# Five weight tiles fetched during the recurrence, a gate product moved into it, and a search moved between dot products

## Chip, cores and metric

One Trainium2 chip, eight cores running the same program on their own 32 of 256 tokens. The metric is device time in microseconds (us) of the slowest core, lower is better. The engines are PE (matmul), DVE (vector), ACT (scalar), POOL (GpSimd) and SP, which here only issues transfers.

## What is computed

Two transformer blocks, one after the other, on 256 tokens of width 2048. Only the end of the second block is touched by the change:

```python
y_rwkv = (group_norm(y) * lnx_w + lnx_b + bonus) * g   # g = sigmoid(gl) @ g2
x = x + concat([y_rwkv, y_attn]) @ w_out
h2 = rmsnorm(x, norm2_w)
q = h2 @ w_pq                        # 8 heads x 2 halves x 128
s1, i1 = top_k(q[:, :, 0] . keys0, 16); s2, i2 = top_k(q[:, :, 1] . keys1, 16)
best, ci = top_k(s1[i] + s2[j], 16)  # 16 of 16384 experts for each head
act = gelu(h2 . u_tab[expert]) * softmax(best)
x = x + sum_k act_k * v_tab[expert_k]
out = rmsnorm(x, normf_w)
```

`y` comes from a recurrence over the 256 tokens (RWKV7, both directions), computed in chunks of 64 tokens.

## The kernel before

The first 1230 us are dense products with streamed weights; the change does not touch them but for the layout of two operands. Then come three stages.

**The recurrence** (about 1250 to 1439 us). Five slots are worked through in the order 0, 1, 3, 2, 4 (`ORDER`, counter g = 0 to 4). A slot has five levels l of 64x64 products (L1749), right-hand sides and results (L1802 to L1828). Work of other parts is set between the levels by hand, in `attention(g, l)` of each engine: PE does eight of the sixteen output tiles in g = 3 (`out_tile`, L1677), ACT issues the transfer of the gate weights in (3, 0) (L640). The operands `AQ` and `BG` hold [channel chunk, slot, version, token], so a slot is spread over 8 pieces; the gate weights go into the used pieces of slots 0 and 1 of `BG`.

**The tail** (1439 to 1523 us). y is normed on DVE, ACT and PE (L1295 to L1311); between, ACT issues the transfers of the sub-keys and two norm weights (L693 to L695) and PE multiplies the gate (L1840, 32 instructions). Then PE does output tiles 8 to 15, DVE norms the row (L1315 to L1327), PE does query tiles 16 to 31 (`query_tile`, also recorded at L1677). `tiles` are 1 MB each; SP issues all 32 (L443), into eight places (`TILES_HELD`), tile p when tile p - 8 is used: `sp.wait_ge(tile_mm, p - TILES_HELD + 1)`. Tiles 6 and 7 wait for the end of g = 2. After tile 25 PE gives the key scores of head 0, after tile 31 those of head 1. Each core has two of these head searches, each over 128 rows (four heads x 32 tokens). DVE searches head 0 and then head 1 (`choose(h)`, L1333 to L1361). Behind the tiles PE also spreads the normed row over the partitions (L1882) and ACT copies it to `hb` (L716).

**The gathers** (1501 to 1721 us). There are 32 experts for each row. POOL issues 64 indirect transfers of 1 MB (128 rows of 8 KB, L789): four of u_tab, four of v_tab, and so on, into six places (`GATHERS = 6`); transfer e waits until the dot product or the sum that read transfer e - 6 is done. The first 32 need head 0's choice, the others head 1's. DVE makes one dot product for each row of u (`hb` times the row, L1381), after four of them ACT the gelu, DVE the gate (L1384) and its spread (L1385), and PE sums the rows of v (L1889). The dot products come only when both searches and the softmax of both heads are done.

```python
choose(0)
choose(1)
...
for b in range(SLOTS // 4):
    for j in range(4 * b, 4 * b + 4):
        v.wait_ge(row_in[e % GATHERS], 16 * (e // GATHERS + 1))
        V.tensor_tensor_reduce(out=junk, in0=rows[:, e % GATHERS], in1=hb, ...)
```

Of the kernel before, what the change touches and what calls it, by code (L numbers as in the profile page):

```python
# [26 lines left out]
P = 128  # L27
# [48 lines left out]
TILES_HELD = 8  # L76

# [10 lines left out]
OWN_DVE = {step: n + 1 for n, step in enumerate(("copied", "gained", "turned", "mean", "rstd", "normed", "gate", "final", "final_mean", "out"))}  # L88
OWN_ACT = {step: n + 1 for n, step in enumerate(("squares", "root", "queries0", "turned0", "scores0", "queries1", "turned1", "scores1", "spread", "spread1", "spread2", "spread3", "gate", "final_squares", "final_root"))}
OWN_PE = {step: n + 1 for n, step in enumerate(("turned", "mean", "turned0", "scores0", "turned1", "scores1", "spread", "spread1", "spread2", "spread3", "final_mean"))}  # L90
AFTER_DVE = {step: n + 1 for n, step in enumerate(("means", "normed", "roped", "maxima", "probs", "bonus", "bonus_scaled"))}
# [14 lines left out]
def build(nc, A):  # L106
    V, S_, PE, G_ = nc.vector, nc.scalar, nc.tensor, nc.gpsimd
    with ExitStack() as ctx:
# [20 lines left out]
        tiles = [b[:, 2 * i * BLK:2 * (i + 1) * BLK] for b in (wring, hbuf, sring) for i in range(2)] + [xT[:, 0:2 * BLK], arena[:, 5120:5120 + 2 * BLK]]  # L129
# [61 lines left out]
        AQ = words(10752, 5120).rearrange("p (c k v t) -> p c k v t", c=8, k=SLOTS_RWKV, v=2)  # L191
        BG = words(15872, 5120).rearrange("p (c k v t) -> p c k v t", c=8, k=SLOTS_RWKV, v=2)
# [13 lines left out]
        BGt = words(29696, 1024, P)  # L206
# [17 lines left out]

        AQs, BGs = ([b[:, :, n].rearrange("p c v t -> p c (v t)") for n in range(SLOTS_RWKV)] for b in (AQ, BG))

# [9 lines left out]
        gate_w = BGs[0:2]  # L236
# [9 lines left out]
        htok, xg, hT = words(2048, 512), words(2560, 512), words(3072, 512, P)  # L246
        qtok, qT = words(3584, 512).rearrange("p (h n) -> p h n", h=2), words(1024, 512).rearrange("p (h l t) -> p h l t", h=2, l=2)

        skT = words(2048, 2048, P, buf=xT)
# [17 lines left out]
        f_sq, f_m, f_s, f_y, f_t = (words(13920 + i, 1) for i in range(5))  # L267
        g_sq, g_m, g_s, g_y, g_t = (words(13925 + i, 1) for i in range(5))
        xtok, normf, fin = words(13952, 512), words(14464, 512), words(14976, 512)
        norm2 = words(14976, 512)  # L270
# [90 lines left out]

        def tile_in(p):
            k, times = p % TILES_HELD, p // TILES_HELD + 1
            return slot_in[k], 16 * (times + (k < 4))

# [20 lines left out]
        def _(sp):  # L386
# [40 lines left out]
            for p in range(TILES):  # L427
                if p < 2:
                    for n in range(2 * p, 2 * p + 2):

                        sp.wait_ge(*raw_read(BLOCKS - RING + n))
                elif p < 6:

                    sp.wait_ge(blk_mm, BLOCKS)
                elif p < TILES_HELD:

                    if p == 6:
                        sp.wait_ge(bd_done, 3)
                    else:
                        sp.wait_ge(att_pe, AFTER_PE["mixed"])  # L440
                else:
                    sp.wait_ge(tile_mm, p - TILES_HELD + 1)
                sp.dma_start(tiles[p % TILES_HELD], A["w_tail"][p]).then_inc(tile_in(p)[0], 16)  # L443

# [3 lines left out]
        def _(act):  # L448
# [180 lines left out]
            def attention(g, l):  # L629
# [8 lines left out]
                if (g, l) == (3, 0):  # L638
                    for k in range(2):
                        act.dma_start(gate_w[k], A["gate_w"][:, 1024 * k:1024 * (k + 1)].rearrange("p (c n) -> p c n", n=P)).then_inc(lora_in, 16)  # L640
# [153 lines left out]
        def _(v):  # L794
# [580 lines left out]
            for b in range(SLOTS // 4):  # L1375
                for j in range(4 * b, 4 * b + 4):
                    e = 8 * b + j % 4
                    v.wait_ge(row_in[e % GATHERS], 16 * (e // GATHERS + 1))
                    if j:
                        v.wait_ge(dots_done, j)  # L1380
# [688 lines left out]
```

## Time and profile before

| what | value |
|---|---|
| median of 3 runs (lowest, highest) | 1725.69 us (1724.96, 1726.34) |
| the profiled execution: its time, its span | 1722.88 us, 1721.1 us (core 1, the slowest) |
| spans of the eight cores | 1705.3 to 1721.1 us |
| granted PE clock, mean of each core | 0.909 to 0.913 of full |
| PE, DVE, ACT, POOL busy | 86%, 53%, 39%, 10% of the span |
| read from HBM | 353 MB |

The busy shares are means over stages that differ: PE is at its limit until 1440 us, and 5 to 60% busy behind that, where the transfers run at 340 GB/s. So the stages are read one by one: windows of the span, the order of instructions in time, and the waits. In a line of the order in time, the figures are start and duration in us, and what stands in square brackets is the idle time of the engine ahead of it and who ended it.

### The profile page before, as it was taken

What the parts mean: (1) busy time and instruction counts of PE and PEld (TensorE: products, weight loads), DVE (VectorE), ACT (ScalarE), POOL (GpSimd) and SP (SyncE); (2) the same over time, 40 slices, a digit from 0 to 9 for tenths busy, and PEclk for the clock granted to TensorE, in tenths of its full rate; (3) what the DMA queues carried; (4) which work ended last, traced back from release to release, by engine and by line L of the source; (5) the groups of instructions that cost most, each with busy time, mean ns of one, the idle gap of its engine ahead of it and who ended that gap; (6) DMA issues with size and microseconds to landing.
All of it is one profiled execution on the core that took longest, in us unless ns stands there. A gap on an engine that the chain in (4) does not pass through costs nothing.

```text
span 1721.1 us, 34166 instructions; the slowest of 8 cores (1705.3 to 1721.1 us)
## 1 busy us (share of the span) xinstructions
PE 1477.4 (86%) x15070; PEld 1219.1 (71%) x15070; DVE 918.7 (53%) x1303; ACT 676.4 (39%) x965; POOL 176.1 (10%) x174
## 2 busy tenths in 40 slices
PE   7999999999999999999999998889978878523223
PEld 6888888888888888788888887666777766100000
DVE  5555786665565655445454556466655422253442
ACT  4444644455555555444444443454433333010000
POOL 0000001210000000000000000000035310032331
PEclk9999999999999999999999999899989898655555
DMA  7765556666666666566666667767630162979997
GB/s 221 245 199 175 172 160 182 200 195 207 199 205 198 203 203 202 177 198 202 203 200 204 198 203 215 241 231 247 200 108 2 53 220 100 339 264 338 343 335 276
DMA packets 85029, 355.65 MB, mean 207 GB/s; under 512 B 9232, under 2 KB 11664, under 8 KB 72336
## 3 DMA queue, kind: packets, MB, share of 16 engines
q1 hardware_dynamic: 71856, 277.40, 52.1%
q0 software_dynamic: 9216, 67.11, 11.3%
q10 hardware_dynamic: 3808, 8.93, 1.7%
q8 instruction: 119, 1.95, 0.4%
q14 instruction: 30, 0.25, 0.1%
HBM read 353.15 MB, written 0.26 MB: 205 GB/s over the span
## 4 chain that ended last, share of the span: by engine, by line
PE 75%; DMA 13%; DVE 6%; issue 2%; ACT 1%; another core or an unknown queue 1%; SPq 0%; POOL 0%; ACTq 0%; POOLq 0%; DVEq 0%
PE ps L1440 20%; PE ps L1441 20%; PE ps L1442 20%; DMA arena<-in_u_tab,arena 5%; PE ps L1749 4%; DMA arena<-in_v_tab,arena 4%; DMA arena<-in_w_narrow 2%; DMA wring<-in_w_tail 1%; DMA wring<-in_w_in 1%; PE ps L1677 1%; DVE arena L1381 1%; PE ps L1438 1%; DVE sring L806 1%; PE ps L1889 1%
## 5 line engine op out<-in xcount | busy, mean ns | idle before, releaser
L806 DVE TENSOR_TENSOR sring<-wring,sring 128x1024 bf16<-128x1024 f32 x418 | 511.5, 1227 | 495.5 <-ACT sring L454 494.9
L454 ACT ACTIVATE sring<-wring 128x1024 bf16<-128x1024 f32 x418 | 439.4, 1054 | 422.4 <-PE ps L1442 402.4
L1440 PE MATMUL ps<-hbuf,sring 128*128 128x256 bf16 x2064 | 565.3, 274 | 10.8 <-DVE aux L1141 9.5
L1441 PE MATMUL ps<-hbuf,sring 128*128 128x256 bf16 x2064 | 564.9, 274 | 0.0
L1442 PE MATMUL ps<-hbuf,sring 128*128 128x256 bf16 x2064 | 564.8, 274 | 0.0
L1440 PE MATMUL ps<-arena,sring 128*128 128x256 bf16 x1280 | 349.6, 273 | 4.0 <-DVE arena L966 4.0
L1441 PE MATMUL ps<-arena,sring 128*128 128x256 bf16 x1280 | 349.5, 273 | 0.0
L1442 PE MATMUL ps<-arena,sring 128*128 128x256 bf16 x1280 | 349.5, 273 | 0.0
L1440 PEld LDWEIGHTS ps<-hbuf,sring 128*128 128x128 bf16 x2064 | 202.7, 98 | 54.5 <-issue 17.9
L1441 PEld LDWEIGHTS ps<-hbuf,sring 128*128 128x128 bf16 x2064 | 202.8, 98 | 24.1
L1442 PEld LDWEIGHTS ps<-hbuf,sring 128*128 128x128 bf16 x2064 | 202.8, 98 | 24.1
L1889 PE MATMUL ps<-arena 128*32 128x512 f32 x256 | 59.8, 1036 | 138.9 <-DMA arena<-in_v_tab,arena 76.3
L1889 PEld LDWEIGHTS ps<-arena 128*32 128x32 f32 x256 | 7.1, 142 | 191.4 <-DVE arena L1385 130.7
L1440 PEld LDWEIGHTS ps<-arena,sring 128*128 128x128 bf16 x1280 | 125.5, 98 | 18.9 <-DVE arena L966 4.3
L1442 PEld LDWEIGHTS ps<-arena,sring 128*128 128x128 bf16 x1280 | 125.5, 98 | 14.8
L1441 PEld LDWEIGHTS ps<-arena,sring 128*128 128x128 bf16 x1280 | 125.5, 98 | 14.7
L1381 DVE CUSTOM_DVE_ANT_0 arena<-arena 128x2048 f32<-128x2048 f32 x32 | 73.3, 2292 | 99.9 <-DMA arena<-in_u_tab,arena 99.4
L1749 PE MATMUL ps<-arena 64*64 64x64 f32 x2400 | 85.1, 230 | 20.4 <-DVE arena L1257 9.7
L1749 PEld LDWEIGHTS ps<-arena 64*64 64x64 f32 x2400 | 80.5, 145 | 29.4 <-issue 18.1
L721 ACT ACTIVATE arena<-arena 128x4 f32<-128x4 f32 x8 | 1.7, 207 | 176.9 <-DVE arena L1381 176.9
L548 ACT ACTIVATE aux<-aux 128x256 f32<-128x256 f32 x64 | 26.7, 417 | 103.4 <-DVE aux L975 103.4
L748 POOL TENSOR_TENSOR aux<-xT 128x256 f32<-128x256 f32 x32 | 24.8, 776 | 379.0 <-DVE xT L836 379.0
(392 smaller groups left out, 1176.4 us busy)
## 6 DMA issues: line engine op xcount, KB each, us to landing
wring<-in_w_in SPq DMA_DIRECT2D x136, 512.0 KB, 4.5
wring<-in_mlp_in SPq DMA_DIRECT2D x128, 512.0 KB, 4.1
wring<-in_mlp_out SPq DMA_DIRECT2D x128, 512.0 KB, 4.2
arena<-in_w_narrow SPq DMA_DIRECT2D x36, 512.0 KB, 6.2
wring<-in_w_out SPq DMA_DIRECT2D x32, 512.0 KB, 4.1
wring<-in_w_tail SPq DMA_DIRECT2D x8, 1024.0 KB, 8.9
hbuf<-in_w_tail SPq DMA_DIRECT2D x8, 1024.0 KB, 12.8
sring<-in_w_tail SPq DMA_DIRECT2D x8, 1024.0 KB, 16.1
```

Source lines behind the costliest of these rows:

```text
L454: S_.activation(sv[:, n % RING, 0], wv[:, n % RING], ACT.Copy).then_inc(hi_done, 1)
L548: S_.activation(sqr[:, r], rl[:, r], ACT.Square)
L748: G_.tensor_tensor(n_sq[:, r], x3[:, 2 * i + r], x3[:, 2 * i + r], ALU.mult).then_inc(sq_chunk, 1)
L806: V.tensor_tensor(sv[:, n % RING, 1], wv[:, n % RING], sv[:, n % RING, 0], ALU.subtract).then_inc(lo_done, 1)
L1381: V.tensor_tensor_reduce(out=junk, in0=rows[:, e % GATHERS], in1=hb, scale=1.0, scalar=0.0, op0=ALU.mult, op1=ALU.add, accum_out=dots[:, j ...
L1438: ins = mm(out, wv[:, b % RING, k], h32[:, kt], start=first, stop=last)
L1440: mm(out, sv[:, b % RING, 0, k], hi(kt)[:, at], start=first, stop=False)
L1441: mm(out, sv[:, b % RING, 0, k], lo(kt)[:, at], start=False, stop=False)
L1442: ins = mm(out, sv[:, b % RING, 1, k], hi(kt)[:, at], start=False, stop=last)
L1677: ins = mm(ps[TO * q:TO * q + TO, bank, 0:tile.shape[-1]], lhs, tile[:, q], start=first, stop=last)
L1749: ins = mm(out[b:b + HD, (c % 4) * HD:(c % 4 + 1) * HD], lhs[b:b + HD], rhs[b:b + HD], start=True, stop=True)
L1889: ins = mm(ps[TO * q:TO * q + TO, 0, :], gelu_spread[:, j], rows[:, e % GATHERS, 512 * q:512 * q + 512], start=j == 0, stop=j == SLOTS - 1)
```

## The change

1. `AQ` and `BG` hold [slot, chunk, version, token]: a slot is one piece of 1024 words. When slots 0 and 1 are used, two tiles fit into each operand's pieces, and again for slots 2 and 3.
2. Five more places: tiles 16 to 20 get places of their own and are issued by SP during the recurrence: 16 and 17 behind g = 1, 18 and 19 behind g = 3, 20 into the gate weights' place. Tiles 21 to 31 go through the eight places. Tile 7 is issued ahead of tile 6, as soon as the attention is mixed in g = 2.
3. SP issues the gate weights (at the start of the recurrence), both norm weights and the sub-keys; ACT issues none of them.
4. PE multiplies the gate in g = 4, two chunks in each of levels 0 to 3; DVE folds it with lnx_w, lnx_b and the bonus in levels 0 and 3, so that behind the norm two operations are left of four.
5. The row is spread behind tiles 21 and 22.
6. The dot products begin behind head 0's search. Head 1's search is cut in three and set behind dot products 4, 5 and 6. The softmax is made for each head.

```diff
-        AQ = words(10752, 5120).rearrange("p (c k v t) -> p c k v t", c=8, k=SLOTS_RWKV, v=2)
+        AQ = words(10752, 5120).rearrange("p (k c v t) -> p c k v t", c=8, k=SLOTS_RWKV, v=2)
...
-            for p in range(TILES):
...
+            sp.wait_ge(blk_mm, BLOCKS)
+            for p in range(2, 6):
+                load_tile(p)
+            sp.wait_ge(prep_done, 3)
+            for k in range(2):
+                sp.dma_start(gate_w[k], A["gate_w"][:, 1024 * k:1024 * (k + 1)].rearrange("p (c n) -> p c n", n=P)).then_inc(lora_in, 16)
+            sp.wait_ge(r_ready, 4)
+            load_tile(KD)
+            load_tile(KD + 1)
+            sp.dma_start(norm2, A["norm2"]).then_inc(norm2_in, 16)
+            sp.dma_start(normf, A["normf"]).then_inc(normf_in, 16)
+            sp.wait_ge(att_pe, AFTER_PE["mixed"])
+            load_tile(7)
+            sp.wait_ge(bd_done, 3)
+            load_tile(6)
+            for p in range(TILES_HELD, KD):
+                sp.wait_ge(tile_mm, p - TILES_HELD + 1)
+                load_tile(p)
+            sp.wait_ge(ym_ready, 1)
+            load_tile(KD + 2)
+            load_tile(KD + 3)
+            sp.wait_ge(vt_ready, 10)
+            sp.dma_start(skT, A["subkeys"].rearrange("p (h n) -> p h n", n=P)).then_inc(sk_in, 16)
+            sp.wait_ge(att_pe, AFTER_PE["gate"])
+            load_tile(KD + 4)
+            for p in range(KD + TILES_BESIDE, TILES):
+                sp.wait_ge(tile_mm, tile_before(p) + 1)
+                load_tile(p)
...
             act.wait_ge(y_dve, 3)
-            act.dma_start(skT, A["subkeys"].rearrange("p (h n) -> p h n", n=P)).then_inc(sk_in, 16)
-            act.dma_start(norm2, A["norm2"]).then_inc(norm2_in, 16)
-            act.dma_start(normf, A["normf"]).then_inc(normf_in, 16)
             S_.activation(ysq, yr, ACT.Square).then_inc(y_act, 1)
...
+                if (g, l) == (4, 0):
+                    link(V.tensor_tensor(bonus_gate, bv, per_channel("lnx_b", 8, TO), ALU.add))
+                if (g, l) == (4, 3):
+                    v.wait_ge(att_pe, AFTER_PE["gate"])
+                    V.tensor_tensor(gain_gate, product, per_channel("lnx_w", 8, TO), ALU.mult)
+                    V.tensor_tensor(bonus_gate, bonus_gate, product, ALU.mult).then_inc(att_dve, 1)
...
-            link(V.tensor_tensor(yr, yr, per_channel("lnx_w", 8, TO), ALU.mult))
-            link(V.tensor_tensor(yr, yr, per_channel("lnx_b", 8, TO), ALU.add))
-            v.wait_ge(att_dve, AFTER_DVE["bonus_scaled"])
-            link(V.tensor_tensor(yr, yr, bv, ALU.add))
-            v.wait_ge(att_pe, AFTER_PE["gate"])
-            V.tensor_tensor(yo[:, 0:8], yr, ps[:, 7, 0:T].rearrange("p (c t) -> p c t", t=TO), ALU.mult).then_inc(yo_rwkv, 1)
+            link(V.tensor_tensor(yr, yr, gain_gate, ALU.mult))
+            V.tensor_tensor(yo[:, 0:8], yr, bonus_gate, ALU.add).then_inc(yo_rwkv, 1)
...
+                if g == 4 and l < 4:
+                    for c in (2 * l, 2 * l + 1):
+                        for k in range(2):
+                            ins = mm(ps[:, 7, c * TO:(c + 1) * TO], gate_w[k][:, c], go[:, k], start=k == 0, stop=k == 1)
...
             for p in range(KD, KD + HALF):
                 query_tile(p)
+                if p == KD + TILES_BESIDE:
+                    pe.wait_ge(own_dve, OWN_DVE["normed"])
+                    spread_tokens(0)
+                    spread_tokens(1)
+                if p == KD + TILES_BESIDE + 1:
+                    spread_tokens(2)
+                    spread_tokens(3)
...
-            choose(0)
-            choose(1)
...
             for b in range(SLOTS // 4):
                 for j in range(4 * b, 4 * b + 4):
+                    dot(j)
+                    if j == 2:
+                        gate_weights(0)
+                    if j == 4:
+                        best_keys(1)
+                    if j == 5:
+                        best_pairs(1)
+                    if j == 6:
+                        chosen_experts(1)
                 v.wait_ge(gelu_done, b + 1)
+                if b == 1:
+                    gate_exponents(1)
+                if b == 3:
+                    gate_weights(1)
```

`best_keys`, `best_pairs` and `chosen_experts` are the three parts of `choose`, with the same instructions.

## Rows read from the trace of the kernel before

**Rows 1.** Windows: us from start, length, busy us of each engine, PE clock, DMA share, GB/s

```profile
1454.50:1522.50 68.00, 35.98 (x350) 12.72 (x342) 19.68 (x78) 8.05 (x15) 5.80 (x6) 0.64 0.99 339
1522.50:1531.50 9.00, 0.00 (x0) 0.00 (x0) 8.21 (x12) 1.51 (x2) 4.19 (x2) 0.50 0.02 9
1531.50:1712.20 180.70, 57.85 (x248) 6.85 (x248) 70.66 (x76) 1.65 (x8) 54.62 (x57) 0.52 0.98 337
1712.20:1721.10 8.90, 2.52 (x10) 0.70 (x10) 2.08 (x6) 2.21 (x4) 0.00 (x0) 0.50 0.08 29
```

**Rows 2.** POOL in order of time: the first gather, the seventh, and one further on

```profile
1501.31 1.11 POOL L789 DMA_INDIRECT arena<-in_u_tab,arena  x1 [81.12 <-DVE arena L1361]
...
1527.04 2.98 POOL L789 DMA_INDIRECT arena<-in_v_tab,arena  x1 [18.58 <-DVE arena L1381]
...
1544.96 0.93 POOL L789 DMA_INDIRECT arena<-in_v_tab,arena  x1 [2.75 <-DVE arena L1381]
```

**Rows 3.** The page's costliest groups: the dot products

```profile
L1381 DVE CUSTOM_DVE_ANT_0 arena<-arena 128x2048 f32<-128x2048 f32 x32 | 73.3, 2292 | 99.9 <-DMA arena<-in_u_tab,arena 99.4
```

**Rows 4.** In order of time, 1461 to 1515 us: query tiles, head 0's search, row spread

```profile
1461.87 1.93 PE L1677 MATMUL ps<-wring,arena 128*32 128x256 f32 x32 [0.67 <-DVE arena L1322]
...
1469.28 1.94 PE L1677 MATMUL ps<-hbuf,arena 128*32 128x256 f32 x16 [2.77 <-DMA hbuf<-in_w_tail]
...
1487.90 1.93 PE L1677 MATMUL ps<-wring,arena 128*32 128x256 f32 x16 [0.54 <-DMA wring<-in_w_tail]
...
1491.17 0.49 DVE L1333 MAX8 arena<-arena 128x8 f32<-128x128 f32 x2 [27.95 <-ACT arena L713]
...
1500.24 0.17 DVE L1361 CAST arena<-arena 128x16 uint32<-128x16 f32 x1
...
1513.44 2.09 PE L1882 MATMUL ps<-arena,tail_cst 32*128 32x512 f32 x8
```

**Rows 5.** In order of time, 1440 to 1455 us: norm, gate product, output tiles

```profile
1440.42 0.35 ACTq L693 DMA_DIRECT2D xT<-in_subkeys  x1
...
1441.98 0.42 ACT L696 ACTIVATE arena<-arena 128x256 f32<-128x256 f32 x1 [5.60 <-issue]
...
1442.99 6.52 PE L1840 MATMUL ps<-arena 128*128 128x32 f32 x32
...
1445.54 0.43 DVE L1305 TENSOR_TENSOR arena<-arena 128x256 f32<-128x256 f32 x1
1446.00 0.43 DVE L1306 TENSOR_TENSOR arena<-arena,par 128x256 f32<-128x256 f32 x1
...
1449.62 0.42 DVE L1311 TENSOR_TENSOR arena<-arena,ps 128x256 f32<-128x256 f32 x1 [2.27 <-PE ps L1840]
...
1450.10 3.64 PE L1677 MATMUL ps<-wring,arena 128*32 128x512 f32 x16 [0.58 <-DVE arena L1311]
```

**Rows 6.** Windows of the recurrence (columns as in rows 1)

```profile
1248.00:1262.00 14.00, 11.68 (x206) 10.95 (x208) 8.33 (x15) 4.11 (x10) 10.47 (x9) 0.76 0.95 326
1262.00:1370.00 108.00, 89.03 (x2036) 82.56 (x2034) 58.53 (x92) 39.95 (x95) 39.85 (x24) 0.91 0.01 4
1372.00:1408.00 36.00, 28.61 (x642) 20.84 (x639) 4.54 (x11) 11.42 (x25) 1.27 (x1) 0.91 0.92 297
...
1417.00:1432.40 15.40, 14.94 (x464) 14.21 (x464) 4.89 (x12) 6.85 (x18) 1.43 (x2) 1.00 0.01 3
```

**Rows 7.** PE in order of time, recurrence: first and last of three long unexplained waits

```profile
1268.43 10.92 PE L1749 MATMUL ps<-arena 64*64 64x64 f32 x288 [3.22 <-issue]
...
1401.45 0.56 PE L1749 MATMUL ps<-arena 64*64 64x64 f32 x10 [3.16 <-issue]
```

**Rows 8.** The page's transfer queues: instructions (packets, MB, share)

```profile
q8 instruction: 119, 1.95, 0.4%
```

**Rows 9.** Windows of the tail, by PE clock (columns as in rows 1)

```profile
1453.20:1467.60 14.40, 9.46 (x106) 3.45 (x98) 3.10 (x8) 3.50 (x5) 0.00 (x0) 0.97 0.89 282
1467.60:1490.60 23.00, 14.92 (x130) 5.21 (x130) 0.00 (x0) 0.86 (x2) 0.00 (x0) 0.50 1.00 339
```

More of the change, by code:

```diff
@@ L205, in build @@
         RS = words(27648, 512, HD)
-        BGt = words(29696, 1024, P)
+        BGt = words(30208, 1024, P)
         UV = words(31232, 1024, P)
@@ L235, in build @@
         vtok2, PRo, PTo = words(1280, 512, P), words(5120, 1024, P), words(6144, 1024, P)
-        gate_w = BGs[0:2]
+        gate_w = [words(28160 + BLK * k, BLK, P) for k in range(2)]
         vo, bv = words(7168, 256, TO), words(7424, 256, TO)
@@ L266, in build @@
         dots, hidden = words(13856, 32), words(13888, 32)
[L267 to L270, printed above, removed]
+        f_sq, f_m, f_s, f_y, f_t = (words(1860 + i, 1, buf=aux) for i in range(5))
+        g_sq, g_m, g_s, g_y, g_t = (words(1865 + i, 1, buf=aux) for i in range(5))
+        xtok, fin = words(7168, 512), words(14976, 512)
+        norm2, normf = words(1024, 512, buf=aux), words(2048, 512, buf=aux)
         gelu_spread = words(15488, SLOTS * TO, TO)
@@ L705, in _, with gelu @@
             S_.preload_act_table(ACT.Copy)
-            act.wait_ge(own_dve, OWN_DVE["rstd"])
+            for q in range(4):
+                act.wait_ge(own_pe, OWN_PE["spread"] + q)
+                S_.activation(hb[:, 512 * q:512 * q + 512], ps[:, 2 + q % 2, :], ACT.Copy).then_inc(own_act, 1)
+            def gelu(b):
+                act.wait_ge(dots_done, 4 * b + 4)
+                S_.activation(hidden[:, 4 * b:4 * b + 4], dots[:, 4 * b:4 * b + 4], ACT.Gelu).then_inc(gelu_done, 1)
             for h in range(2):
@@ new lines, in _, with dot @@
+            best_keys(0)
+            best_pairs(0)
+            chosen_experts(0)
+            gate_exponents(0)
+            v.wait_ge(own_act, OWN_ACT["spread3"])
+            def dot(j):
+                e = 8 * (j // 4) + j % 4
+                v.wait_ge(row_in[e % GATHERS], 16 * (e // GATHERS + 1))
+                if j:
+                    v.wait_ge(dots_done, j)
+                V.tensor_tensor_reduce(out=junk, in0=rows[:, e % GATHERS], in1=hb, scale=1.0, scalar=0.0, op0=ALU.mult, op1=ALU.add,
+                                       accum_out=dots[:, j:j + 1]).then_inc(dots_done, 1)
@@ L1689, in query_tile @@
                 h, pair = p // HALF - 2, p % HALF
-                tile = tiles[p % TILES_HELD].rearrange("p (k q n) -> p k q n", k=2, q=4)
+                tile = tiles[tile_at(p)].rearrange("p (k q n) -> p k q n", k=2, q=4)
                 for k in range(2):
@@ L1879, in _ @@
             key_scores(1)
-            pe.wait_ge(own_dve, OWN_DVE["normed"])
-            for q in range(4):
-                mm(ps[:, 2 + q, :], same_token[TO * q:TO * q + TO], htok[TO * q:TO * q + TO], start=True, stop=True).then_inc(own_pe, 1)
             for j in range(SLOTS):
```

117 lines of the change are left out of this document (60 added, 57 removed).

## The prediction

> **What bounds the kernel now.** I read the page for the shares, then windows of the end of the span, then the order of instructions in time. Up to 1440 us PE sets the time. Behind that the transfers do. From 1454.5 to 1522.5 us they are 0.99 busy at 339 GB/s [rows 1]: 16 tiles and the first six gathers, 22 transfers of 1 MB, so 68.0 / 22 = 3.09 us each. From 1522.5 to 1531.5 us they stand still for 9.0 us. From 1531.5 to 1712.2 us they are 0.98 busy again: 58 gathers in 180.7 us, 3.115 us each. Then 8.9 us of last sums and norm follow [rows 1]. A dot product takes 2.29 us and DVE waits for rows of u_tab, 99.4 us in all [rows 3]: in the gather stage DVE has time to spare. So the reader is to see one stream: what is taken off it, or out of the hole in it, comes off the time.
>
> The hole: six gathers were issued from 1501.31 us on; no place came free before the first dot product was done, and that waited for both searches. The seventh was issued at 1527.04 us, and that issue took 2.98 us where later ones take 0.93 [rows 2]. The bytes flowed 4.5 us after its start.
>
> **The parts of the change.** I call the start of the first output tile behind the recurrence S, 1450.10 us before [rows 5].
>
> *Five tiles beside the recurrence.* The transfers are 0.01 busy from 1262 to 1370 us and from 1417 us on [rows 6], so there is room. The stream behind S holds 11 tiles instead of 16: 5 x 3.10 = **-15.5 us**. (3.10 is also what PE's waits show: tile 19 at 1469.28 us, tile 25 at 1487.90 us [rows 4].)
>
> *ACT issues nothing behind the norm.* The first issue began at 1440.42 us, the square at 1441.98 us [rows 5]: -1.56 us, and all behind it moves along.
>
> *Two operations for four, and no gate product.* From L1305's end at 1445.97 us to L1311's end at 1450.04 us were 4.07 us [rows 5]; two operations at the pitch of 0.46 us (L1305 to L1306) are 0.92: -3.15 us. Together **-4.7 us**.
>
> *The gate product in g = 4.* 32 instructions took 6.52 us [rows 5], with PE at half clock (the two output tiles behind took 3.64 us, two query tiles as large 1.93 us at 1461.87 us [rows 4, 5]). In g = 4 PE is at full clock and 14.94 of 15.40 us busy [rows 6], so nothing covers it: 6.52 / 2 = **+3.3 us**. Bounds 0 and 6.5. DVE's three new operations (0.43 each) lie in time that it has, as PE sets that stage; without that cover they would cost 1.3.
>
> *Transfers beside PE.* The recurrence now gets 6.5 MB more (five tiles, sub-keys 1, norm weights 0.5): 20 us more of busy transfers, while the gate weights' 1 MB only moves to an earlier busy stretch. PE has three waits of over 3 us for nothing that the profile names, 3.2 us the first and the last [rows 7]. They end at 1268, 1393 and 1401 us, inside or behind the two stretches (50 us) where transfers are 0.92 to 0.95 busy [rows 6]. Three in 50 us would be 1.2 in 20 us. I take one: **+3.2 us**; bounds 0 and three, 9.6. The Trainium skill (Runtime: NRT & Kernel Launch, "Instruction fetch mechanics") says that an engine refills its instructions in 16 KiB blocks by its own DMA queue, and that the cost is mostly hidden; the queue's row, 119 packets and 1.95 MB, is 16.4 KB a packet [rows 8], so the block size agrees, and the waits look like such fetches queued behind data. By that rule this term is 0 and the sum 3.2 us lower.
>
> *The operands' layout.* The same elements, in runs of at least 64 words as before, for DVE and PE. I take 0; the work over all slots is done ahead of the last levels of the dense product or beside it. Bounds -0.5 and +0.5.
>
> *SP's order.* SP waits in order, so everything behind a wait is late with it. The waits for g = 1, g = 3, and g = 4 stand where SP had nothing to issue; tiles 8 to 15 are issued as before. 0. The last, tile 20, goes out some 20 us ahead of S and takes about 10 to land; if late, it holds up PE by its remainder.
>
> *Row spread and waits in PE.* 2.09 us at half clock [rows 4], now among tiles that are already there; with two waits for ACT's copies under 2 us, counted below.
>
> *When the gathers begin.* PE needs, from S: output tiles, 8.9 us as before (1450.10 to 1458.96), norm and turning 2.9 (to 1461.87), ten query tiles at 0.97, spread, turn and waits 2, scores and copy 1.2: S + 24.5 us for head 0's search; the landing of tile 25, now fifth in the stream, would allow it no earlier than S + 24 (before it was tenth, 37.8 us behind S; less 5 x 3.1 is 22.3, plus its product and scores). The search until the first issue takes 1501.31 - 1491.17 = 10.14 us [rows 2, 4], then 2.5 us to the first bytes (4.5 as above, less the 2.0 by which that issue was long). So bytes at S + 37.1 if PE is at full clock. PE, though, now stands idle just ahead of S where it had the gate product, and may do the output tiles at half clock for longer: 0 to 4.8 us more (each tile 1.82 instead of 0.97, two were slow before); I take 2.0, giving S + 39.1. The tiles' own transfers end at S + 4.4 + 11 x 3.09 = S + 38.4. The hole is then 0.7 us instead of 9.0: **-8.3 us**.
>
> *The second search between dot products.* The ring holds six transfers. With bytes from time G, row e is there at G + 3.12 (e + 1). Dot product 4 (e = 8) is done at G + 30.5; the three search parts, 9.2 us in all, put dot product 7's end at G + 47.0. That frees transfer 17's place; the stream wants 17 at G + 53.0, so 6.0 us ahead, 3.5 with the issue latency. Transfer 18 waits for the first sum of the second four, about G + 49.9, wanted at G + 56.2. So the stream doesn't run dry: 0. If that cover were gone, it would cost up to the search, 9.2.
>
> **The sum.** S moves by -4.7 + 3.3 + 3.2 = +1.8; the stream is shorter by 15.5, the hole by 8.3: 1.8 - 15.5 - 8.3 = **-22.0 us**. Against the profiled execution: span 1721.1 to 1699.1, its own time 1722.88 to 1700.9. The median shown is 2.8 us above that execution; I set the change against it: 1725.69 - 22.0 = 1703.7 us.
>
> **The rivals.** A measurement of this kernel can tell about 0.2%, 3.5 us, from no change.
>
> *Low clock.* For it: PE's clock fell to 0.50 from 1467.6 us on, when PE waited for tiles, and had been 0.97 while it had output tiles and query tiles at hand [rows 9]. If it stays at half from S on, the output tiles take 4.8 us more, ten query tiles 9.6, the rest 1.2: bytes at S + 52.7, a hole of 14.3 us. Sum 1.8 - 15.5 + 5.3 = -8.4, 1717.3 us. Against it: PE will have its tiles at hand. Chance 0.12.
>
> *The search starves the stream a little.* For it: the gather issued at 1527.04 us stood 2.98 us, with a dot product running from 1526.91 us. If the parts of the search hold POOL's issues likewise, transfers 14 to 17 go out later. Priced at the whole search less the 3.5 us to spare: +5.7, so -16.3, 1709.4 us. Chance 0.08. The Trainium skill (SBUF — State Buffer, "SBUF: two separate sides") has it as a lock: POOL can't write the descriptors of its transfers while some vector operations run. The 2.98 us agree.
>
> *The ring lags for good: slower.* Place: the round of eight gathers, 8 x 3.115 = 24.9 us. A place is used for 6 x 3.115 = 18.7 us, of which landing and reading take nearly all; if DVE enters each round late by the search and POOL's issues stay behind dot products at 2.98 us instead of 0.93, each issue comes 2.05 us later and two of them follow each other in the dot products' turn, 4.1 us a round, over 8 rounds +33: -22.0 + 33 = +11, 1737 us. It decides "slower" from 28.1 us a round on (22.0 + 3.5 over 8 rounds is 3.2 us). Against it: DVE waits for rows 99.4 us [rows 3], so it catches up within one round, and the issues in mid-stage took 0.93 beside the same dot products [rows 2]. Chance 0.04.
>
> *The hole stays and PE's waits grow:* the tiles bring their 15.5, but waits (9.6) and gate product (6.5) stand at their upper bounds and the hole is as before: -4.7 + 6.5 + 9.6 - 15.5 = -4.1, at the edge of what can be told; with one us more it is no change. Chance 0.02.
>
> **How the numbers follow.** Forecast as summed: 0.74; its own range is -27 (no stall, half the gate product hidden) to -16 (three stalls). Low clock 0.12, starved 0.08, slower 0.04, same 0.02. Predicted 1703.7. The range 1697 to 1714 takes in the forecast's bounds and the starved stream and leaves out most of the low clock. Faster 0.94, same 0.02, slower 0.04.
>
> **What would show it.** Windows: S near 1452; transfers busy without a hole over 2 us from S + 4 until 9 us ahead of the end; 75 transfers of 1 MB in 233 us. Order of time: first gather at S + 35 to 38, dot product 0 before tile 31 is far behind. Gate product near 3.3 us in g = 4. PE's unexplained waits in the recurrence about 3 us above before. Wrong, if the gathers' pitch rises above 3.2 us, if a hole over 5 us stands ahead of them, or if S comes later than 1457.

## The result and the profile after

The changed kernel took 1699.69 us (median of four runs, 1697.05 to 1702.13) against 1725.33 of the kernel before (four runs, 1722.20 to 1726.34): ratio 0.9854 [0.9834, 0.9874], 25.2 us less by the ratio, or between 21.7 and 28.6 by its interval (25.6 by the medians). Executions in which the cores of one die had a lower clock and took longer are left out of every count and median here. The prediction had -22.0. The execution whose profile is shown took 1702.13 us with a span of 1700.3 (core 1, the slowest of 1679.9 to 1700.3).

The windows of the end, beside [rows 1]. S, the start of the first output tile, is at 1450.78 us here.

```profile
1454.50:1489.00 34.50, 25.79 (x304) 10.55 (x296) 11.93 (x45) 7.12 (x13) 0.95 (x1) 0.85 0.98 328
1489.00:1492.00 3.00, 2.48 (x24) 0.90 (x28) 0.00 (x0) 0.00 (x0) 2.19 (x4) 0.50 0.66 186
1492.00:1691.40 199.40, 61.66 (x282) 8.10 (x274) 87.12 (x123) 6.95 (x15) 71.06 (x61) 0.51 0.98 335
1691.40:1700.30 8.90, 2.52 (x10) 0.70 (x10) 2.08 (x6) 2.21 (x4) 0.00 (x0) 0.50 0.08 29
```

Eleven tiles are in 34.5 us, 3.0 us at a share of 0.66 stand where 9.0 us stood at 0.02, and then 64 gathers take 199.4 us, 3.116 each, as before. The last 8.9 us are the same to the tenth. PE's clock in the first window is 0.85, where the tail of before fell to 0.50 while it waited for tiles [rows 9].

POOL in order of time, beside [rows 2]: the first gather, the sixth and the seventh to ninth.

```profile
1488.05 1.11 POOL L829 DMA_INDIRECT arena<-in_u_tab,arena  x1 [66.97 <-DVE arena L1409]
...
1494.26 0.94 POOL L829 DMA_INDIRECT arena<-in_v_tab,arena  x1 [0.27 <-issue]
...
1498.89 2.98 POOL L829 DMA_INDIRECT arena<-in_v_tab,arena  x1 [3.69 <-DVE arena L1432]
1502.14 2.94 POOL L829 DMA_INDIRECT arena<-in_v_tab,arena  x1 [0.27 <-issue]
1505.35 0.94 POOL L829 DMA_INDIRECT arena<-in_u_tab,arena  x1 [0.27 <-issue]
```

The first gather goes out 37.3 us behind S, before 51.2. The seventh now comes 4.6 us behind the sixth; before it waited 18.6 us [rows 2]. Order of time from the norm on, beside [rows 4, 5]:

```profile
1445.48 0.42 ACT L730 ACTIVATE arena<-arena 128x256 f32<-128x256 f32 x1 [4.05 <-DVE arena L1347]
...
1449.38 0.43 DVE L1352 TENSOR_TENSOR arena<-arena 128x256 f32<-128x256 f32 x1
1450.30 0.43 DVE L1355 TENSOR_TENSOR arena<-arena 128x256 f32<-128x256 f32 x1
1450.78 3.64 PE L1754 MATMUL ps<-wring,arena 128*32 128x512 f32 x16 [3.72 <-DVE arena L1355]
...
1460.67 0.69 DVE L1359 TENSOR_TENSOR arena<-ps,aux 128x512 f32<-128x512 f32 x1 [9.94 <-PE ps L1754]
1463.58 5.98 PE L1754 MATMUL ps<-arena,xT 128*32 128x256 f32 x80 [0.67 <-DVE xT L1364]
...
1477.92 0.49 DVE L1377 MAX8 arena<-arena 128x8 f32<-128x128 f32 x2 [12.99 <-ACT arena L754]
...
1496.32 2.29 DVE L1432 CUSTOM_DVE_ANT_0 arena<-arena 128x2048 f32<-128x2048 f32 x1 [8.96 <-DMA arena<-in_u_tab,arena]
```

No ACT issue stands ahead of the square, no long product beside it, and two DVE operations behind the norm. PE takes five query tiles in one run (x80) with no wait for a transfer. The dot products' group on the page has kept its waits for rows of u_tab, 104.1 us against 99.4 [rows 3]. The gate weights no longer come in pieces of 512 bytes: the page's row of packets, before and after, has 2048 fewer under 2 KB.

```profile
DMA packets 85029, 355.65 MB, mean 207 GB/s; under 512 B 9232, under 2 KB 11664, under 8 KB 72336
DMA packets 83237, 355.65 MB, mean 209 GB/s; under 512 B 9232, under 2 KB 9616, under 8 KB 70544
...
L1432 DVE CUSTOM_DVE_ANT_0 arena<-arena 128x2048 f32<-128x2048 f32 x32 | 73.4, 2292 | 104.4 <-DMA arena<-in_u_tab,arena 104.1
```

**How the stages were compared.** One core's stage scatters by a few microseconds from core to core, so each stage below is a mean over the eight cores of one profiled execution, read in each core's order of time. "To mean" is from the recurrence's start (SP's first issue of an output tile) to the norm's first product, "norm" from there to S, "lost" the transfers' missing share in the stretch from S + 30 to S + 110. The unedited kernels were profiled twice; two profiles of the same kernel differ by up to 0.3 us in the first column and 1.0 from S to the end, so a difference under 1 us behind S says nothing. The last column is the median of the kernel's own runs; these come from several chips, and the median of the kernel before was 1722.9 us beside e1 to e8 and 1725.3 to 1725.6 beside the others, so the column can't carry differences of 2 us either.

```
                         to mean  norm   S to    S to  lost  mean  measured
                                         gather  end         span  time
before                    205.5   11.1   49.4   268.2   8.0  1715.5  1725.3
before, again (e11)       205.3   10.8   49.7   267.5   7.6  1715.0  1724.6
e8 gate weights early     203.9   11.2   49.6   265.5  7.0   1711.3  1721.7
e9 gate weights whole     204.6   11.2   49.8   267.3  7.3   1714.9  1724.3
e1 no tiles beside        207.8    6.3   49.2   262.0   0.7  1707.5  1713.1
e3 gate product behind    205.7    8.4   36.9   248.9  0.7   1693.8  1703.2
e4 ACT's issues           207.6    7.8   35.2   246.6  1.0   1692.0  1700.7
e6 8 MB more              211.2    6.3   36.3   245.7  2.6   1694.5  1703.0
e7 gate weights late      207.2    6.3   36.1   246.9  2.4   1691.4  1699.8
e2 search first           207.3    6.3   35.4   249.2   5.6  1693.9  1703.9
e12 search in one         207.3    6.3   35.4   248.8   3.2  1693.5  1702.9
e5 search twice           207.6    6.3   35.8   253.9   9.2  1698.7  1708.4
after                     207.4    6.3   36.1   247.3   2.0  1693.2  1699.7
after, again (e10)        207.7    6.3   36.1   248.3   2.0  1693.9  1700.6
```

Read down: S moved by (207.4 + 6.3) - (205.5 + 11.1) = -2.9 us, and -2.1 between the second profiles; the rest fell from 267.8 (mean of two) to 247.8, or to 247.0 if the five kernels with the changed tail are averaged (after, e10, e4, e6, e7). The mean span moved by -22.3 and not by -2.9 - 20.9 = -23.8, because the recurrence itself began 1.4 us later in the profile after (0.3 in the second pair). Over all fourteen profiles its start scatters from 1229.9 to 1232.1 us, on both kernels alike; counted from the span's start, S moved by -1.5 and -1.9 us.

### The profile page after: what moved, and what is told of

Read it like the earlier page. It is cut to its first block, busy times and chain, and to the rows that moved or that the text cites. A ratio compares the mean times of both kernels' runs of the same rounds, so it can differ in the third digit from the quotient of the medians.

```text
span 1700.3 us, 34173 instructions; the slowest of 8 cores (1679.9 to 1700.3 us)
## 1 busy us (share of the span) xinstructions
PE 1474.4 (87%) x15070; PEld 1217.5 (72%) x15070; DVE 920.9 (54%) x1308; ACT 678.4 (40%) x968; POOL 185.1 (11%) x174
## 3 DMA queue, kind: packets, MB, share of 16 engines
q0 software_dynamic: 9216, 67.11, 11.6%
## 4 chain that ended last, share of the span: by engine, by line
PE 76%; DMA 12%; DVE 6%; issue 2%; ACT 2%; POOL 1%; SPq 0%; ACTq 0%; POOLq 0%; DVEq 0%
PE ps L1507 20%; PE ps L1508 20%; PE ps L1509 20%; DMA arena<-in_u_tab,arena 5%; PE ps L1826 4%; DMA arena<-in_v_tab,arena 3%; DMA arena<-in_w_narrow 2%; PE ps L1754 2%; DMA wring<-in_w_in 1%; DVE arena L1432 1%; POOL arena L829 1%; PE ps L1505 1%; DVE sring L846 1%; PE ps L1971 1%; DMA xT<-in_x 1%
## 5 line engine op out<-in xcount | busy, mean ns | idle before, releaser
L1432 DVE CUSTOM_DVE_ANT_0 arena<-arena 128x2048 f32<-128x2048 f32 x32 | 73.4, 2292 | 104.4 <-DMA arena<-in_u_tab,arena 104.1
L1826 PEld LDWEIGHTS ps<-arena 64*64 64x64 f32 x2400 | 80.0, 144 | 28.6 <-issue 17.3
```

The lines of the kernel that those rows point to most:

```text
L1826: ins = mm(out[b:b + HD, (c % 4) * HD:(c % 4 + 1) * HD], lhs[b:b + HD], rhs[b:b + HD], start=True, stop=True)
```

## The experiments

**e1: the tiles alone.** The rest of the change without the five tiles beside the recurrence.

```diff
-    TILES_BESIDE = 5
+    TILES_BESIDE = 0
-            load_tile(KD)
-            load_tile(KD + 1)
...
-            load_tile(KD + 2)
-            load_tile(KD + 3)
...
-            load_tile(KD + 4)
```

> The changed kernel with tiles 16 to 20 no longer fetched during the recurrence: all sixteen query tiles go through the eight places behind S. Theory (one stream bounds the end): 5 x 3.10 = 15.5 us more than the changed kernel, about 1715 us; no hole, because head 0's choice is ready before the last tile has landed. The time from the first output tile to the last gather's issue grows from 224 to about 239 us, the gathers' own 186.6 us stay. Rival (PE and DVE set the start of the gathers, the tiles ride beside them): 0 to 5 us more, about 1702 us.

Median 1713.06 us of seven runs (1711.6 to 1715.1), ratio 0.9941 [0.9929, 0.9952] against the kernel before; beside the change's 0.9854 that is 15.0 us for the tiles, give or take 4 by the two intervals. Windows of its tail (core 1) and the two gathers around the dot product's first start:

```profile
1455.00:1500.00 45.00, 32.20 (x284) 11.21 (x276) 11.93 (x45) 7.12 (x13) 0.02 (x1) 0.69 0.99 334
1500.00:1526.00 26.00, 10.56 (x82) 3.10 (x82) 10.14 (x13) 2.73 (x5) 15.85 (x11) 0.50 0.99 341
1526.00:1700.00 174.00, 51.96 (x228) 6.26 (x224) 76.81 (x110) 4.22 (x10) 53.02 (x53) 0.51 0.99 338
```

```profile
1499.98 1.11 POOL L821 DMA_INDIRECT arena<-in_u_tab,arena  x1 [78.55 <-DVE arena L1401]
...
1513.08 2.98 POOL L821 DMA_INDIRECT arena<-in_v_tab,arena  x1 [5.95 <-DVE arena L1424]
```

The share is 0.99 throughout: with head 1's search between the dot products the hole is gone even where the tiles stand behind S as before (0.7 us lost), and from S to the end it is 5.9 us shorter than before. The tiles then bring 14.2 (262.0 to 247.8), which is 5 x 3.10 = 15.5 less the 1.3 us more of lost transfers (2.0 against 0.7). In the recurrence they cost nothing: 207.8 without them, 207.4 and 207.7 with them. The rival, 0 to 5 us, has fallen.

**e2: both searches ahead of the dot products.**

```diff
             gate_exponents(0)
+            best_keys(1)
+            best_pairs(1)
+            chosen_experts(1)
             v.wait_ge(own_act, OWN_ACT["spread3"])
...
-                    if j == 4:
-                        best_keys(1)
-                    if j == 5:
-                        best_pairs(1)
-                    if j == 6:
-                        chosen_experts(1)
```

> The changed kernel with head 1's search made ahead of the first dot product, all else kept. Theory (the hole comes from dot products that wait for the second search): the first dot product moves from S + 45.5 to about S + 55, the six gathers end near S + 58, the seventh's bytes come 4.2 us after: a hole of 4 us, about 1704 us. Rival (the search between dot products costs the stream up to 5.7 us, which this kernel gives back): same time as the changed kernel or faster, 1699 or less.

1703.29 and 1704.49 us; too few runs for a ratio. The stretch shows it without one (core 5; POOL's sixth and seventh gather, then windows):

```profile
1490.82 0.94 POOL L829 DMA_INDIRECT arena<-in_v_tab,arena  x1 [0.27 <-issue]
...
1508.11 2.97 POOL L829 DMA_INDIRECT arena<-in_v_tab,arena  x1 [16.36 <-DVE arena L1435]
```

```profile
1506.00:1508.00 2.00, 0.00 (x0) 0.00 (x0) 1.86 (x3) 0.00 (x0) 0.00 (x0) 0.50 0.28 107
1508.00:1510.00 2.00, 0.00 (x0) 0.00 (x0) 2.00 (x1) 0.00 (x0) 1.89 (x1) 0.50 0.00 0
1510.00:1512.00 2.00, 0.00 (x0) 0.00 (x0) 1.86 (x3) 0.00 (x0) 1.73 (x2) 0.50 0.23 33
```

The seventh gather again waits 16 us for the first dot product, and from S + 50 to S + 72 4.0 us of transfers are lost, where the change loses 0.2: the hole of 4.2 that the theory told. From S to the end it is 249.2 us against 247.3 and 248.3, so 1 to 2 us of it show in the time of the stage; the two runs are 3 to 5 us above the change's median. With tiles beside or behind, the hole is there when the search stands ahead and gone when it doesn't. Its worth in time isn't the same in both: 5.9 us with the tiles behind (before against e1), 1.4 us with the tiles beside (249.2 against 247.8). Why e2 loses 4 us of transfers and only 1.4 us of time isn't shown.

**e5: each part of head 1's search twice.** `expert_keys` is `chosen_experts` without its last copy.

```diff
                     if j == 4:
                         best_keys(1)
+                        best_keys(1)
                     if j == 5:
                         best_pairs(1)
+                        best_pairs(1)
                     if j == 6:
+                        expert_keys(1)
                         chosen_experts(1)
```

> The changed kernel with every part of head 1's search made twice (some 9 us more of DVE between dot products 4 and 7; the results are the same). Theory (six places give the stream 3.5 us to spare): dot product 7 ends at G + 56, gather 17 is late by 9.2 less 3.5: 5.7 us more, about 1705.4 us, with a hole of that size in the transfers. Rival 1 (the stream is starved already): all 9 us more, 1709. Rival 2 (more to spare than worked out): under 2 us more.

Seven runs, six of 1707.4 to 1710.0 us and one of 1720.7; their median is 8.7 us above the change's. The ratio, 0.9939 [0.9890, 0.9987], is too wide to size it (14.7 us above the change's, give or take 9); the stages do that. POOL (core 5) in the stretch, and windows behind it:

```profile
1520.85 0.94 POOL L829 DMA_INDIRECT arena<-in_v_tab,arena  x1 [2.48 <-DVE arena L1435]
1528.80 0.96 POOL L829 DMA_INDIRECT arena<-in_v_tab,arena  x1 [7.02 <-DVE arena L1435]
1536.84 0.94 POOL L829 DMA_INDIRECT arena<-in_u_tab,arena  x1 [7.08 <-DVE arena L1435]
1545.80 0.94 POOL L829 DMA_INDIRECT arena<-in_u_tab,arena  x1 [8.02 <-DVE arena L1435]
```

```profile
1538.00:1542.00 4.00, 0.00 (x0) 0.00 (x0) 3.69 (x11) 0.00 (x0) 0.00 (x0) 0.50 0.77 262
1542.00:1546.00 4.00, 0.00 (x0) 0.00 (x0) 3.59 (x8) 0.42 (x2) 0.20 (x1) 0.50 0.00 0
```

Each place comes free 8 to 9 us behind the last, at the pace of a doubled search part and a dot product; the stream takes one in 3.1. Of some 9 us more search, 6.1 us show in the time from S to the end (253.9 against 247.8) and 7.2 in lost transfers (9.2 against 2.0). So the change has 2 to 3 us in hand there, where the prediction had 3.5: by the stage the expected 5.7 us more came (6.1). The runs' 8.7 alone would fit the first rival, all 9 us more, but that one needs a stream that is starved already, and the changed kernel loses only 0.2 to 0.3 us of transfers in this stretch. The edge is near: DVE in the same stretch of the changed kernel (core 1) has no idle between these dot products.

```profile
1520.59 2.29 DVE L1432 CUSTOM_DVE_ANT_0 arena<-arena 128x2048 f32<-128x2048 f32 x1 [12.10 <-DMA arena<-in_u_tab,arena]
...
1525.68 2.29 DVE L1432 CUSTOM_DVE_ANT_0 arena<-arena 128x2048 f32<-128x2048 f32 x1
...
1530.81 2.29 DVE L1432 CUSTOM_DVE_ANT_0 arena<-arena 128x2048 f32<-128x2048 f32 x1
...
1536.50 2.29 DVE L1432 CUSTOM_DVE_ANT_0 arena<-arena 128x2048 f32<-128x2048 f32 x1
...
1545.20 2.29 DVE L1432 CUSTOM_DVE_ANT_0 arena<-arena 128x2048 f32<-128x2048 f32 x1 [5.53 <-DMA arena<-in_u_tab,arena]
```

**e12: the search in one piece.** All three parts behind dot product 4.

```diff
                     if j == 4:
                         best_keys(1)
-                    if j == 5:
                         best_pairs(1)
-                    if j == 6:
                         chosen_experts(1)
```

> The changed kernel with all three parts of head 1's search behind dot product 4. Theory of the ring: the same three searches and four dot products end at the same time, transfer 15 is asked for 6 us later but still 2 us before the stream wants it; the gathers take 186.6 us as in the changed kernel, within 1 us. Rival (the cut is needed): the stream runs dry behind dot product 4, 2 to 4 us more.

One run, 1702.86 us, beside 1700.57 of the change on the same chip. POOL (core 3):

```profile
1523.50 0.94 POOL L829 DMA_INDIRECT arena<-in_v_tab,arena  x1 [2.29 <-DVE arena L1432]
1534.97 2.98 POOL L829 DMA_INDIRECT arena<-in_v_tab,arena  x1 [10.54 <-DVE arena L1432]
```

A gather waits 10.5 us for a dot product and then stands 2.98 us itself; from S + 84 to S + 110 1.9 us of transfers are lost in the mean, where the change loses 0.2 to 0.3, and from S to the end it is 1.0 us longer (248.8 against 247.8), no more than two profiles of one kernel differ by. The theory had said 0, the rival 2 to 4. That the stream runs dry for some 1.6 us is shown; that this costs time is not.

**e3: the gate product back behind the norm.** The four DVE operations with it; tile 20, which needs the gate weights' place, goes back into the stream.

```diff
-                if g == 4 and l < 4:
...
+            for c in range(8):
+                for k in range(2):
+                    ins = mm(ps[:, 7, c * TO:(c + 1) * TO], gate_w[k][:, c], go[:, k], start=k == 0, stop=k == 1)
+            ins.then_inc(att_pe, 1)
             pe.wait_ge(yo_rwkv, 1)
...
-            link(V.tensor_tensor(yr, yr, gain_gate, ALU.mult))
+            link(V.tensor_tensor(yr, yr, per_channel("lnx_w", 8, TO), ALU.mult))
...
-    TILES_BESIDE = 5
+    TILES_BESIDE = 4
```

> The changed kernel with the gate product and the four operations back behind the norm; tile 20 then has no place of its own and goes through the stream. Theory: the slot of g = 4 is 3.3 us shorter (29.0 us), the stretch from the mean's product to S grows from 6.3 to 9.6 us, so S itself stays; PE has work just ahead of S, so the output tiles are up to 1 us faster; tile 20 costs 3.1 us: about 1702 us. Rival (the product was covered in g = 4): g = 4 stays at 32.3 us and S comes 3.3 us later, about 1705 us.

1701.38, 1703.18 and 1703.18 us, ratio 0.9851 [0.9731, 0.9971], too wide to decide. By stages: recurrence -1.7 to -2.0, norm +2.0, S to the first gather +0.9. PE around the product (core 1), and further up one long wait ahead of products of g = 4 (core 0):

```profile
1443.58 4.23 PE L1901 MATMUL ps<-arena 128*128 128x32 f32 x32
1448.45 3.64 PE L1738 MATMUL ps<-wring,arena 128*32 128x512 f32 x16 [0.64 <-DVE arena L1349]
```

```profile
1419.72 9.22 PE L1810 MATMUL ps<-arena 64*64 64x64 f32 x225 [1.93 <-issue]
```

The product took 4.23 us here, where it had taken 6.52 [rows 5]; over the eight cores it was 4.2 to 6.9 us, mean 5.4, against 5.7 to 6.9, mean 6.6, before. On core 1 the granted clock was 1.00 from 1443.5 to 1445.5 us and 0.70 behind that, where before it was 0.56 from 1443 to 1446. So behind the norm the product and its operations cost 2.0 us in the changed kernel, not 3.15.

The recurrence gave back 1.7 to 2.0 us and not the 3.3 expected, but not because the product was covered. In g = 4 PE's waits for nothing that the profile names are 1.8 us in the mean of e3's cores (0.7 to 2.7, on every core) and at most 0.2 in both kernels, e1 and e8. Where neither has them the product's price can be read: from the first 64x64 product of g = 4 to the norm's first product e1 takes 27.3 us with the gate product and e8 24.1 without it, +3.2. (e1 also has the new layout of the operands, so this holds both; the layout was not run alone.)

What the move brings otherwise is the place for tile 20. S to the end is 1.1 us longer without it, not 3.1, and the mean spans, 1693.8 against 1693.2 and 1693.9, show no gain from this part of the change at all.

**e4: ACT's three issues again.**

```diff
-            sp.dma_start(norm2, A["norm2"]).then_inc(norm2_in, 16)
-            sp.dma_start(normf, A["normf"]).then_inc(normf_in, 16)
...
-            sp.dma_start(skT, A["subkeys"].rearrange("p (h n) -> p h n", n=P)).then_inc(sk_in, 16)
...
             act.wait_ge(y_dve, 3)
+            act.dma_start(skT, A["subkeys"].rearrange("p (h n) -> p h n", n=P)).then_inc(sk_in, 16)
+            act.dma_start(norm2, A["norm2"]).then_inc(norm2_in, 16)
+            act.dma_start(normf, A["normf"]).then_inc(normf_in, 16)
```

> The changed kernel with the sub-keys and both norm weights issued by ACT ahead of the square again. Theory: the stretch from the mean's product to S grows by 1.56 us, from 6.3 to 7.9 us, and nothing else moves: about 1701.3 us. Rival (the three issues were beside other work): 6.3 us stays.

Four runs of 1697.74 to 1705.06, ratio 0.9845 [0.9753, 0.9937]: 1.6 us can't be seen in it. In the stages it can: norm 7.8 instead of 6.3, +1.5. ACT (core 0) shows the first issue and the square 1.35 us behind it:

```profile
1441.77 0.34 ACTq L726 DMA_DIRECT2D arena<-in_subkeys  x1
...
1443.12 0.42 ACT L729 ACTIVATE arena<-arena 128x256 f32<-128x256 f32 x1 [5.39 <-issue]
```

**e6: 8 MB more beside the recurrence.** Tiles 16 and 17 are fetched four more times each ahead of their last fetch, one after the other.

```diff
+            for n in range(4):
+                for k in range(2):
+                    if n:
+                        sp.wait_ge(extra_in[k], 16 * n)
+                    sp.dma_start(tiles[TILES_HELD + k], A["w_tail"][KD + k]).then_inc(extra_in[k], 16)
...
             load_tile(KD)
             load_tile(KD + 1)
```

> The changed kernel with tiles 16 and 17 fetched four times more before their last fetch: 8 MB, some 25 us of busy transfers more in g = 2. Theory A (PE's unexplained waits are instruction fetches behind data, 3.2 us for 20 us of transfers): these waits grow by 4 us and so does the recurrence, about 1703.7 us. Theory B (these waits come at fixed places and hardly grow with traffic, as the changed kernel's own trace hints, 11.4 us against 12.3 before): under 1 us more.

Median about 1703.0 us of eight runs, ratio 0.9867 [0.9828, 0.9906]. The recurrence is 3.6 us longer than the change's, as the first theory said, and PE's waits for nothing that the profile names are 14.4 us in the mean of the cores against 11.3 and 11.6. A window of it (core 7), and a wait (core 0):

```profile
1330.00:1360.00 30.00, 24.71 (x638) 22.76 (x634) 6.72 (x16) 10.00 (x25) 3.23 (x3) 0.91 0.77 266
```

```profile
1359.54 0.38 PE L1889 MATMUL ps<-xT,arena 128*64 128x64 f32 x2 [1.91 <-issue]
```

So transfers can lengthen the recurrence. The added waits are not spread over it: each of the eight cores has one of 1.5 to 3.4 us between 124 and 127 us behind the recurrence's start, in g = 2, where no core of the changed kernel waits. There the transfers' share is 0.5 to 1.0 in e6. Yet the change's own do not, and two windows of it (core 1) show that they were there, at 0.37 and 0.30 where 0.01 had been:

```profile
1320.00:1340.00 20.00, 14.63 (x260) 13.79 (x260) 12.18 (x16) 5.99 (x17) 11.99 (x7) 0.84 0.37 134
...
1420.00:1435.00 15.00, 14.47 (x377) 14.02 (x378) 4.61 (x10) 5.45 (x15) 1.08 (x1) 1.00 0.30 107
```

Its three longest of these waits are where they were before, 3.2 us in the first slots [rows 7] and two of 2.5 and 2.6 beside the tiles that were fetched there already:

```profile
1395.70 1.07 PE L1754 MATMUL ps<-arena 128*32 128x512 f32 x8 [2.52 <-issue]
...
1403.35 0.56 PE L1826 MATMUL ps<-arena 64*64 64x64 f32 x10 [2.62 <-issue]
```

Not every such wait needs a transfer. One of 1.54 to 1.55 us stands about 86 us behind the start on every core of both kernels; on core 1, before and after, it ends at these instructions, in the kernel before with the transfers 0.01 busy around it [rows 6]:

```profile
1318.44 0.34 PE L1802 MATMUL ps<-xT,arena 128*64 128x64 f32 x4 [1.55 <-issue]
1321.14 0.34 PE L1881 MATMUL ps<-xT,arena 128*64 128x64 f32 x4 [1.54 <-issue]
```

**e7, e8, e9: the gate weights.** e8 and e9 are the kernel before with the gate weights in a place of whole pieces, issued by SP at the start (e8) or by ACT in g = 3 as before (e9). e7 is the changed kernel with the issue back in g = 3, in its whole place.

```diff
-        gate_w = BGs[0:2]
+        gate_w = [words(28160 + BLK * k, BLK, P) for k in range(2)]
...
+                if p == 6:
+                    sp.wait_ge(prep_done, 3)
+                    for k in range(2):
+                        sp.dma_start(gate_w[k], A["gate_w"][:, 1024 * k:1024 * (k + 1)].rearrange("p (c n) -> p c n", n=P)).then_inc(lora_in, 16)
```

> The kernel before with one part of the change: the gate weights issued by SP at the start of the recurrence, into a place in one piece. If the gate weights' transfer beside the output tiles lengthened g = 3: g = 3 falls from 47.8 to 46.7 us and the time by 1.1 us to 1724.2 us. If not: 47.8 us and 1725.3 us.

> The kernel before with the gate weights in one piece (rows of 4 KB instead of 512 bytes), still issued by ACT in (3, 0). g = 3 and g = 4 together took 77.4 us before, 75.9 with the weights whole and early. If the 512-byte pieces were the cost: 76 us again. If the time of the transfer was: 77.4 us. The whole time moves by 1.5 us at most, less than a run can tell.

> The changed kernel with the gate weights issued by ACT in (3, 0) again, into their new place. If their transfer beside the output tiles was what made g = 3 longer (47.8 us before, 46.7 after, mean of cores): g = 3 is 1.1 us longer, about 1700.8 us. If it was their 512-byte pieces, or tiles 6 and 7 asked for together: g = 3 stays at 46.7 us, 1699.7 us.

e8 gave 1718.67 to 1725.06 us in seven runs and 1739.10 in an eighth (ratio 0.9982 [0.9931, 1.0033]), e9 1724.32 in its one run, e7 1699.75 to 1700.54 in three (0.9883 [0.9760, 1.0007]). None of the intervals decides. By stages, g = 3 and g = 4 together took 77.4 us before, 75.9 in e8 and 76.9 in e9; with the product in g = 4, 79.0 and 79.4 in the change and 79.3 in e7. The issue to landing of the two halves on the slowest core, before, after and in e9, from the trace's DMA rows of this transfer:

```
before   29.4/30.1/30.8 us (min/median/max)
after    14.6/15.4/16.2
e9       11.4/13.9/16.4
```

Early and whole is worth 1.5 us in the kernel before (e8), of which the pieces make 0.5 (e9, one profile). Of the 1.5 us, 1.2 are PE's waits for nothing named: 11.1 us in e8, 12.3 and 12.2 before, 11.9 in e9. In the changed kernel the late issue costs nothing that stands out of the scatter of 0.4 (e7), with 11.4 us of these waits. Why the 1 MB costs PE something in one kernel and not in the other isn't settled.

**e10 and e11: both kernels again,** on the chip of e9 and e12, for the scatter of the stages.

> The changed kernel once more, for a second trace of the same stages: the stages differ from the first trace's means over eight cores by under 0.5 us if these means can carry differences of 1 us.

> The kernel before once more: the same. g = 3 and g = 4 together 77.4 us within 0.5 us; if 76.5 or less, one core's odd value carried the first mean and part of the 1.5 us of the early gate weights goes with it.

1700.57 and 1724.56 us, 24.0 apart; the stages are in the table. g = 3 and g = 4 together are 77.4 us again in e11. The bound of 0.5 us holds ahead of S, but from S to the end the two profiles of the changed kernel are 1.0 us apart.

## Why the prediction was right in its sign and size, and where its terms were off

The forecast's mechanism came as told: one stream, five transfers shorter, and the hole in it closed. Its total of -22.0 lies inside the interval of what was measured (-21.7 to -28.6), and the mean span of the cores moved by -22.3, or -21.1 between the second profiles. That is in part luck: S was told 4 to 5 us too late and the rest behind it 3 to 4 us too short.

- **ACT's issues, -1.56, and the DVE operations, -3.15: right.** The norm stretch is 4.6 to 4.8 us shorter; e4 gives back 1.5 of it. What e3 adds: in the changed kernel's timing the product would have held the norm up for 2.0 us less than [rows 5] said, as PE's clock was not yet down.
- **The gate product, +3.3: right.** e1 against e8, both with the gate weights early, no tile landing in g = 4 and next to no unexplained wait there, has 27.3 instead of 24.1 us, +3.2. e3, which moves the product alone, gave back only 1.7 to 2.0, as 1.8 us of waits appeared in its g = 4.
- **Transfers beside PE, +3.2: the step that failed.** It took three waits in 50 us of busy transfers as a rate, one for each 17 us. The five tiles cost nothing (e1: +0.4 without them), and PE's unexplained waits in the recurrence did not rise by 3 us but fell, from 12.3 and 12.2 to 11.3 and 11.6 us. 8 MB more in g = 2 cost 3.6 (e6), mainly by one more wait on each core and not by longer ones throughout. The count of waits in a busy stretch was no rate. The page of the Trainium skill that was weighed against the rows (Runtime: NRT & Kernel Launch, "Instruction fetch mechanics": mostly hidden) would have made this term 0 and S's move -1.4; S moved by -2.1 to -2.9, so for this change the page was the nearer of the two. If the waits are fetches, the 11 to 12 us of them in every kernel here and the 3.6 us of e6 are not hidden; no run shows that they are fetches.
- **The gate weights "only move", 0: open.** Early and whole they are worth 1.5 us in the kernel before (e8), and issued late they cost nothing in the changed one (e7).
- **S: -2.1 to -2.9 instead of +1.8.** The difference is 3.9 to 4.7 us. 3.2 of it is the term for transfers beside PE; 0.6 to 1.0 more is by how much the waits fell, where they were to rise. The recurrence grew by 1.9 to 2.4 us: 3.2 for the gate product less these 0.6 to 1.0.
- **The stream, -15.5: right.** 15.0 by the ratios of e1 and the change; by stages 14.2, with 1.3 more lost around the first gathers.
- **The hole, 9.0 to 0.7: mis-sized.** On the slowest core of before it was 9.0, in the mean of the cores 7.5; after, it was 1.0 on core 1 and 1.4 to 1.6 in the mean. So -6.0 by lost transfers, and -4.5 to -5.3 by what the stream's 15.5 leaves of the -20.0 to -20.8 from S to the end, instead of -8.3. The 9.0 was read on the one core that the page shows, the slowest; the three longest holes stood on cores 1, 3 and 6, three of the four slowest. The time of the first gather was right: S + 37.3 on that core and S + 36.1 in the mean, with S + 35 to 38 told. The clock term in it, +2.0, was 0 to 1: the output tiles took 9.3 us against 9.3 in the mean of the cores, 9.8 against 8.8 on core 1.
- **The second search, 0: right, with less to spare than told.** 0.3 us lost from S + 84 to S + 110. Twice the search puts the spare at 2 to 3 us (e5); in one piece the stream runs dry for some 1.6 us more (e12).
- **The rivals.** Low clock: the tail's clock was 0.85 and 36.1 us led to the first gather, not 49. Starved stream: issues of 2.98 us beside a dot product stand in the changed kernel too, but the transfers stayed at 0.98. The Trainium skill (SBUF — State Buffer, "SBUF: two separate sides") states that POOL can't write the descriptors of its transfers while some vector operations run; the issues of 2.98 and 2.94 us at 1498.89 and 1502.14, beside dot products, agree, and no time hung on it. Ring that lags for good: DVE waits 104 us for rows, and even with the doubled search (e5) it lost its 7.8 us in one stretch. Hole and waits both staying: e1 has no hole, and PE's waits did not grow.

Open are: what the waits are; why they stand at these places, why e6 adds one in g = 2 and e3 some in g = 4 where the changed kernel, with transfers there too, has next to none; and why early gate weights shorten them in one kernel and not in the other. The operands' layout, taken as 0, was not run alone.

## What to carry to other kernels

Where transfers alone set the time of a stage, count them and look for the hole: moving a transfer ahead of the stage brought nearly its full 3.1 us (14 to 15 us for five), and putting work between the steps that free a ring's places rather than ahead of them brought 5.9 us with the tiles behind and 1.4 with them beside. Read a term that is to be multiplied or removed on several cores: the hole on the slowest core was 1.5 us above the mean. A few unexplained waits near busy transfers are no rate per microsecond of transfer: here they stand at the same few places on all cores, and more traffic added one at a new place. Where such a term matters, compare the places over the cores, and give it a range and no value in the sum. And an experiment that takes a piece of work out can bring in a wait of its own, as e3 did: look at the stage's waits before its time is taken for the price of the work.

## What was not expected of the hardware

- The gate weights, 1 MB in pieces of 512 bytes, took 29 to 31 us to land beside the tiles on the slowest core, and 11 to 16 us in whole pieces.
- 8 MB more at a share of 0.77 beside small products gave PE some 3 us more of waits in a recurrence of 200 us, as one wait more at the same place on all eight cores; the change's own 6.5 MB at shares of 0.3 to 0.4 gave none.
- POOL's issue of a gather took 2.98 and 2.94 us twice in a row where 0.94 is usual, with dot products of 2.29 us on DVE beside them; with six transfers under way the stream kept its share of 0.98.
